# RWKV's step and the other side step change places within each weight slot

**Profile.** The page is one execution under the profiler, slowest core; times in us unless marked ns, Lnnn a source line. Parts: engine busy times, 40 slices in busy tenths (PEclk is TensorE's granted clock), DMA queues, the critical chain, the costliest instruction groups (busy, mean ns, idle before and its releaser), DMA issues.

```text
span 3260.5 us, 51221 instructions
## 1 busy us (share of the span) xinstructions
PE 3206.7 (98%) x21536; PEld 2718.2 (83%) x21536; DVE 1341.2 (41%) x3184; ACT 870.6 (27%) x2565; POOL 84.7 (3%) x143
## 2 busy tenths in 40 slices
PE   8999999999999999999999999999999999999997
PEld 6788888888888888878888888888888888888886
DVE  4335551345514444163541635415453254432531
ACT  3323330224303242042430423204231043311310
POOL 0000000010000100000000000000000000000000
PEclk9999999999999999999999999999999999999999
DMA  6234234443444424444334443444334443344443
GB/s 213 71 124 138 92 124 144 146 152 99 131 155 147 142 98 149 152 141 140 104 119 155 144 133 100 153 149 149 122 123 150 155 145 115 127 155 161 156 150 102
DMA packets 132452, 442.13 MB, mean 136 GB/s; under 512 B 14832, under 2 KB 27248, under 8 KB 131968
## 3 DMA queue, kind: packets, MB, share of 16 engines
q1 hardware_dynamic: 127488, 427.19, 40.0%
q0 software_dynamic: 4736, 11.66, 1.2%
HBM read 427.14 MB, written 4.19 MB: 132 GB/s over the span
## 4 chain that ended last, share of the span: by engine, by line
PE 97%; DVE 2%; issue 0%; DMA 0%; ACT 0%; SPq 0%; POOL 0%
PE psum L890 67%; PE psum L1322 19%; PE psum L884 2%; PE psum L904 1%; PE psum L1124 1%; PE psum L1137 1%; PE psum L1081 1%; PE psum L1140 1%; PE psum L1157 1%; PE psum L1266 1%; PE psum L1249 0%; PE psum L1219 0%; PE psum L1222 0%; PE psum L1204 0%; PE psum L1039 0%
## 5 line engine op out<-in xcount | busy, mean ns | idle before, releaser
L890 PE MATMUL psum<-hT,slots 128*128 128x256 f32 (+2 forms) x8832 | 1993.0, 384 | 8.1 <-DMA con<-in_consts 3.0
L890 PEld LDWEIGHTS psum<-hT,slots 128*128 128x128 f32 x8832 | 1661.4, 190 | 276.7 <-issue 30.8
L1322 PE MATMUL psum<-gT,slots 128*128 128x256 f32 (+1 forms) x2816 | 615.4, 381 | 0.3 <-DVE hT L1426 0.2
L1322 PEld LDWEIGHTS psum<-gT,slots 128*128 128x128 f32 x2816 | 533.9, 190 | 78.5 <-issue 0.5
L1426 DVE SCALAR_TENSOR_TENSOR hT<-hT,psum 128x256 f32<-128x256 f32 (+2 forms) x128 | 54.1, 423 | 619.3 <-PE psum L1322 504.9
L816 ACT ACTIVATE last<-psum 128x2 f32<-128x2 f32 x352 | 60.2, 171 | 891.4 <-PE psum L890 891.3
L890 PE MATMUL psum<-mixT,slots 128*128 128x256 f32 (+2 forms) x1024 | 227.1, 382 | 2.0 <-DVE hT L1426 1.7
L890 PEld LDWEIGHTS psum<-mixT,slots 128*128 128x128 f32 x1024 | 193.6, 190 | 34.3 <-issue 6.6
L1876 DVE TENSOR_SCALAR tmpG<-raw,par 128x256 f32<-128x256 f32 (+2 forms) x176 | 62.5, 355 | 379.2 <-ACT raw L817 379.1
L584 ACT ACTIVATE scr<-hT 128x256 f32<-128x256 f32 (+2 forms) x120 | 47.6, 419 | 587.7 <-DVE hT L1445 564.3
L1876 DVE TENSOR_SCALAR gT<-raw,par 128x256 f32<-128x256 f32 (+2 forms) x176 | 62.3, 354 | 318.2 <-ACT raw L817 318.0
(11 more groups left out here) (245 smaller groups left out, 2389.2 us busy)
## 6 DMA issues: line engine op xcount, KB each, us to landing
slots<-in_weights SPq DMA_DIRECT2D x792, 512.0 KB, 3.4
hT<-in_x SPq DMA_DIRECT2D x8, 512.0 KB, 5.1
out<-prpt POOLq DMA_DIRECT2D x8, 512.0 KB, 3.0
tab<-in_tables SPq DMA_DIRECT2D x6, 512.0 KB, 5.3
raw<-rows POOLq DMA_DIRECT2D x24, 128.0 KB, 3.2
gT<-rows POOLq DMA_DIRECT2D x24, 64.0 KB, 2.5
con<-in_consts SPq DMA_DIRECT2D x1, 1434.0 KB, 10.3
tab<-in_tables SPq DMA_DIRECT2D x2, 544.0 KB, 5.2
```

The source lines that it names most:

```text
L890: ins = mm(psum[:, i % 2, :n], lhsT, rhs, start=k == 0, stop=k == len(pairs) - 1)
L1322: ins = mm(psum[:, i % 2, :n], w[:, e * P:(e + 1) * P], gT[:, k, first:first + n], start=k == 0, stop=k == KF - 1)
```

**Timings so far.**

| what | before |
|---|---|
| median of three runs | 3260.95 us |
| profiled execution, its time | 3262.39 us |
| profiled execution, its span | 3260.5 us |
| TensorE matmul busy | 3206.7 us (98%) |
| VectorE busy | 1341.2 us (41%) |
| ScalarE busy | 870.6 us (27%) |
| chain that ended last, TensorE's share | 97% |
| granted clock of TensorE, mean | 0.995 |
| TensorE waits for VectorE's level mask (L1727), all | 4.9 us in 3 waits |
| TensorE busy from 298 to 451 us (slots with side steps) | 151.83 of 153.00 us |

**Reference program.**

```python
for i in range(DEPTH):                       # DEPTH = 2
    proj = h @ w_in[i]
    p_conv, p_swa, p_ret, p_rwkv = split_cols(proj, IN_SIZES)
    y_conv = short_conv_mixer(p_conv, conv_w[i])
    y_swa = swa_mixer(p_swa, swa_sinks[i], cos_a, sin_a)     # windowed attention, 4 heads
    y_ret = retention_mixer(p_ret, cos_r, sin_r)             # retention, 4 heads
    y_rwkv, v_first = rwkv7_mixer(p_rwkv, v_first, vres, ...)  # RWKV-7, 4 heads
    mix = jnp.concatenate([y_conv, y_swa, y_ret, y_rwkv], axis=-1) @ w_out[i]
    h = layer_norm(ALPHA * h + mix, ln1_g[i], ln1_b[i])
    h = layer_norm(ALPHA * h + conv_glu_ffn(h, ffn_w_up[i], ffn_conv_w[i], ffn_w_down[i]), ln2_g[i], ln2_b[i])
```

**Change tried.** The two side programs are given to `together` in the other order, on TensorE, VectorE and ScalarE alike. GpSimd's program is the same. No instruction is added or taken out; before the loop (unit 0's mixers) nothing changes.

```diff
@@ ScalarE
-                together(chain(ffn(u), late(KF, iter(()))), rwkv(u + 1),
-                         chain(side(u + 1), *later_inputs(u, input_tile), finish_tiles(u - 1)))
+                together(chain(ffn(u), late(KF, iter(()))),
+                         chain(side(u + 1), *later_inputs(u, input_tile), finish_tiles(u - 1)), rwkv(u + 1))
@@ TensorE
-                sides = [rwkv(u + 1), chain(side(u + 1), *later_inputs(u, input_tile), finish_tiles(u - 1))]
+                sides = [chain(side(u + 1), *later_inputs(u, input_tile), finish_tiles(u - 1)), rwkv(u + 1)]
```

**Outcome.** The edit cost 0.64% of the run time.

The kernel after took 3282.18 us (median of 4 runs, 3280.51 to 3283.83), the kernel before beside it 3261.16 us. The ratio is 1.0064, with a 95% interval from 1.0046 to 1.0081: slower by 21 us, by the interval 15 to 26. The profiled execution of the kernel after has a span of 3278.7 us, 18.2 us above that of before.

The account below looks back on a forecast made before the run. TensorE was taken as the bound, busy 3206.7 of 3260.5 us. Seven units of 2 to 3 us gave 14 to 20 us of added waits, cut for unseen slack to 12 us more: 3273 us, range 3258 to 3289.

Parts of the forecast that it names:

- Direction: Whole kernel: slower by over 0.2% at 0.63, within 0.2% at 0.30, faster by over 0.2% at 0.07.
- The wait behind the exponentials in slot 10: VectorE's attention step, awaiting ScalarE's exponentials, stands ahead of RWKV's level mask; TensorE waits about 2 us.
- Slot 15: VectorE's update of two chunk matrices stands behind the attention step; TensorE has 3 us more work, so waits 0 to 1.5 us.
- The step that failed: Summing TensorE's waits: seven units of 2 to 3 us give 14 to 20 us; unseen slack may swallow half, leaving 12 us.
- The strongest way to the other side: Exponentials start earlier on ScalarE, no RWKV step waits, level and input-tile waits close: 3256 us; no chance of its own given.

**Why the prediction was right, and where it was short.**

A slot is one weight tile's dense block on TensorE with the side steps behind it. The level mask is VectorE's part in each level of RWKV's inverse, the chunk matrices are its part ahead of RWKV's outputs; TensorE needs both.

**The main cause.** With the swap, VectorE waits for ScalarE's exponentials (a table load of 1.28 us and four exponentials, 1.92 us) and scales the attention rows (1.02 us) ahead of RWKV work for which TensorE comes back next. This happens in slots 10 and 15 of a unit with two tiles. TensorE waited 10.5 us more for RWKV's level mask and 7.3 us for its chunk matrices, 17.8 of the 18.4 us by which its idle time grew (53.8 to 72.2 us), with unchanged busy time (3206.7 and 3206.5 us). With the new order kept on all three engines and only this scaling moved one slot later, the kernel took 3263.64 us in place of 3282.18; with the order of VectorE alone put back it took 3265.01 us. Beside these last two the kernel before took 3261.84 us.

**Direction.** The forecast was slower, 3273 us within 3258 to 3289; measured 3282.18 us. TensorE was taken as the bound with no more than a few microseconds to win, and that held.

**The wait behind the exponentials in slot 10.** The forecast had the exponentials end 4.6 us after the dense block, the mask at 6.7 us, and TensorE waiting about 2 us. In the trace of the first unit they ended 4.1 us after it (371.2 against 367.1 us) and the mask at 6.3 us. TensorE had 4.9 us of other work there (the level's first product and the next dense block, of 272 columns), and waited 1.4 us. In a unit whose dense blocks have 256 columns the other work was 4.7 us, near the forecast 4.6, the mask ended at 6.2 us, and the wait was 1.6 us. So the mechanism was as forecast, and its size some 0.4 to 0.6 us too large for each unit. The forecast took the exponentials' end (4.6 us), the scaling (1.3 us, measured 1.02) and the mask (0.8 us, measured 0.68) too long, and left out the two small instructions ahead of the scaling, which with their gaps took about 0.4 us.

**Slot 15.** The forecast gave 0 to 1.5 us for the chunk matrices behind the second scaling. It was 1.0 to 1.2 us in each of the six units with two tiles, and nothing in the unit with three, where RWKV's outputs come later than the scalings. It is a loss by itself: with the first scaling alone out of the way the kernel took 3271.84 us, and 7.2 us of waits for the chunk matrices stayed.

**The step that failed.** Seven units of 2 to 3 us were summed to 14 to 20 us, and then cut to 12 because slack that the rows don't show "may swallow half". It swallowed nothing: TensorE's idle time grew by 18.4 us and the span by 18.2 us, so the added waits reached the end at full length. The unhalved sum was right, 17.8 us from these two places, and in part by luck: the mask's wait was taken at 2 us a unit and came to 1.5, while that for the chunk matrices came out in the upper part of its 0 to 1.5 us. Two small terms that the forecast had left out of the sum nearly cancelled: the norm of RWKV's output cost 3.0 us, and the waits for input tiles fell by 2.4 us. Both are in the same two units, those with input tiles to come, and are two sides of one order: the input tile's steps now stand ahead of RWKV's norm. In the chain of the kernel after, ScalarE's square root for that norm stood behind an input tile's eight scaled copies (2.79 us) and two table loads (1.28 us each), and VectorE's first steps of the norm behind the input tile's. With VectorE's order alone put back the wait for the norm was gone, so ScalarE's order does not cause it alone.

**The strongest way to the other side.** The exponentials were to start earlier on ScalarE, with RWKV's and the input tiles' waits closing, for 3256 us. The exponentials did start earlier where a copy of RWKV had stood ahead of them: in slot 15 of the first unit the first one started 1.8 us after the dense block, before the change 4.8 us after it, and VectorE's wait for them fell from 38.4 to 28.7 us over the kernel. But only the input tiles gave anything back, 2.4 us.

**What stays open.** The median rose by 21.0 us and the profiled spans by 18.2; the interval, 15 to 26 us, holds both. With VectorE's order put back the kernel was 3.2 us above the one before. In its profiled execution the waits name 1.2 us and a fall of TensorE's granted clock some 1.7 us; how often the clock falls in the executions that were not profiled is not known. With the scaling moved later in the old order the kernel was 3.5 us above, and its profiled execution has a new wait of 2.0 us and two such falls. Whether the wait for the exponentials without the scaling behind it, or the scaling without the wait, would have cost anything was not run.

**What to carry to other kernels.**

When two programs share an in-order queue, look at what each step waits for, not only at how long it works: a step that waits for another engine belongs behind the steps whose results the bounding engine needs next, or one turn later, when its input has long been there. An idle time on an engine off the critical path is harmless only with nothing urgent behind it in the same queue; the same 1.7 us stood in the kernel before at no cost. And where the bounding engine is 98% busy, don't discount the forecast waits for slack that no row shows: here they reached the end at full size.

**What the runs showed of the hardware that was not expected.**

The exposed waits were regular: the added mask wait was 1.6 us in five of the seven units and 1.3 and 1.4 us in the other two, that for the chunk matrices 1.2 us in five of six and 1.0 us in the other. In slots 10 and 15 of the first unit the first exponential started 0.02 us after the table load.

The added waits of 1.0 to 1.6 us did not lower TensorE's granted clock: it was 1.00 from 208 to 2590 us both before and after. Behind two longer waits it fell in some of the profiles. With the scaling one slot later in the old order, a wait of 2.0 us at 1586 us was followed by a clock of 0.50, the level of 1.2 GHz, from 1589 to 1592 us, and the dense block behind the wait took 5.41 us in place of 3.72. A wait of 2.4 us for the mean of a norm, between 3012 and 3034 us, stands in all six profiles. In three of them the clock behind it was 0.50 for about 3.4 us (the mean from 3000 to 3025 us was 0.93). In the other three, the kernels before and after among them, it stayed at 1.00.
